# A fifth conditioning chunk requested two products later, and the branch stage of a two-layer trunk in another order

## The edit

GpSimd asks for the fifth conditioning chunk when all eight products of the first four are done, instead of six. The filler at the start goes from three and five calls to two and two. In the branch stage o_b is turned ahead of the scan's last output; the filler there becomes one call of six; the six branch products are single calls, in turn with the turning of the next branch. ScalarE and VectorE follow: one more weight unit is split in step 7 of the scan, the last merge gate moves ahead of the last step, and gating goes by halves.

```diff
@@ -629,7 +629,7 @@
                     dst, i, _ = mod_place(q, k)
                     if isinstance(q, int) and q == FIRST_MOD:
 
-                        pool.wait_ge(s_macc, KD - 2)
+                        pool.wait_ge(s_macc, KD)
                     else:
                         pool.wait_ge(s_macc, products_before(q) - KD + k + 2)
                     if isinstance(q, int) and q == LATE_MOD and i == 2:
@@ -979,6 +979,8 @@
                     nc.scalar.activation(dst, banks(3)[:, (r % 2) * P:(r % 2) * P + P], ACT.Copy).then_inc(s_oe, 1)
 
                 for i in range(NA):
+                    if i == NA - 1:
+                        merge_done(11)
                     for r in [r for r, (q, _) in enumerate(ROUNDS) if q == i]:
                         if ROUNDS[r][1] == 0 and i + 1 < NA:
                             decay(i + 1)
@@ -993,11 +995,11 @@
                         log_part_hi(2)
                     if i == HEADS_STEP:
                         head_deviation(2 * l + 1)
+                    if i < 8:
+                        sp_.upto(base + 2 * N_WIN + 4 + i + 3, end)
                     if i < 7:
-                        sp_.upto(base + 2 * N_WIN + 4 + i + 3, end)
                         merge_done(4 + i)
                 out_taken(NR - 1)
-                merge_done(11)
 
 
                 def branch_hi(bi):
@@ -1008,12 +1010,12 @@
                         group_hi(group_bank(g + i), x_hi[:, at:at + 512])
 
                 branch_hi(0)
+                sp_.upto(base + 33, end)
+                head_deviation(2 * l + 2)
                 branch_hi(1)
-                sp_.upto(base + 30 + 3, end)
-                head_deviation(2 * l + 2)
-                sp_.upto(base + 32 + 3, end)
+                sp_.upto(base + 35, end)
                 branch_hi(2)
-                sp_.upto(base + 34 + 3, end)
+                sp_.upto(base + 37, end)
 
                 for i in range(4):
                     g = g_layer + 21 + i
@@ -1536,7 +1538,7 @@
                     if i == HEADS_STEP:
 
                         heads(o_a, gate_g, 0)
-                    if i < 7:
+                    if i < 8:
                         sp_.upto(base + 2 * N_WIN + 4 + i + 3, end)
 
 
@@ -1549,9 +1551,9 @@
                     for i in range(2):
                         low_group(g_layer + 15 + 2 * bi + i, 4 + 2 * bi + i, (bi % 2) * 1024 + i * 512)
 
-                def gated(bi):
+                def gated(bi, halves=(0, 1)):
                     b = BRANCHES[bi]
-                    for n in range(2):
+                    for n in halves:
                         c = 15 + 2 * bi + n
                         dve.wait_ge(s_used, base + 30 + 2 * bi + n + 1)
                         if bi == 0 and n == 0:
@@ -1573,14 +1575,16 @@
                                     ch.link(ins)
 
                 branch_low(0)
+                heads(o_c, gate_h, 1)
+                gated(0, (0,))
                 branch_low(1)
-                sp_.upto(base + 30 + 3, end)
-                heads(o_c, gate_h, 1)
-                gated(0)
-                sp_.upto(base + 32 + 3, end)
+                sp_.upto(base + 34, end)
+                gated(0, (1,))
+                gated(1, (0,))
                 branch_low(2)
-                gated(1)
-                sp_.upto(base + 34 + 3, end)
+                sp_.upto(base + 35, end)
+                gated(1, (1,))
+                sp_.upto(base + 37, end)
                 gated(2)
 
                 for i in range(4):
@@ -1964,7 +1968,7 @@
             busy_x(2)
             norm_group(0, 2, 0)
             norm_group(0, 2, 1)
-            busy_x(3)
+            busy_x(2)
             pe.wait_ge(s_macc, KD)
             for half in range(2):
                 for c in (half, 2 + half):
@@ -1984,7 +1988,7 @@
                     norm_group(2 * l, g_layer, 1)
                 before = as_groups_come(2 * l, g_layer)
                 if l == 0:
-                    busy_x(5)
+                    busy_x(2)
                 else:
                     busy(0, 7)
 
@@ -2173,10 +2177,6 @@
                             out_of(r - 1)
                     if i < 8:
                         merge(4 + i)
-                busy_cross(10, NR)
-                out_of(NR - 1)
-
-
                 def branch(bi):
                     b = BRANCHES[bi]
                     src = [o_a, o_b, o_c][b]
@@ -2184,29 +2184,32 @@
                         pe.wait_ge(s_heads, 2 * l + (1 if b == 0 else 2))
                     stage_groups(g_layer + 15 + 2 * bi, src)
 
-                def branch_product(bi):
-                    pe.wait_ge(s_free, g_layer - 1 + 15 + 2 * bi + 2)
-                    for n in range(2):
-                        c = 15 + 2 * bi + n
-                        if c == 15:
-                            pe.wait_ge(s_eva, 30 * l + 30)
-                            pe.wait_ge(s_oe, NR * l + NR)
-                        elif bi > 0:
-                            pe.wait_ge(s_evd, 12 * l + 2 * (2 * (bi - 1) + n + 1))
-                        left = lambda k, t: (x_hi[:, (bi % 2) * 1024 + k * SEQ + t * P:(bi % 2) * 1024 + k * SEQ + t * P + P],
-                                             x_lo[:, (bi % 2) * 1024 + k * SEQ + t * P:(bi % 2) * 1024 + k * SEQ + t * P + P])
-                        product(pe, Unit(base + 30 + 2 * bi + n), left, [ps[:, pair(c) + t, :] for t in range(NT)], N,
-                                True, True, 0)
-
-                pe.wait_ge(s_mask, NR * l + NR)
+                def branch_product(bi, n):
+                    c = 15 + 2 * bi + n
+                    if n == 0:
+                        pe.wait_ge(s_free, g_layer - 1 + 15 + 2 * bi + 2)
+                    if c == 15:
+                        pe.wait_ge(s_eva, 30 * l + 30)
+                    elif c == 16:
+                        pe.wait_ge(s_oe, NR * l + NR)
+                    elif bi > 0:
+                        pe.wait_ge(s_evd, 12 * l + 2 * (2 * (bi - 1) + n + 1))
+                    left = lambda k, t: (x_hi[:, (bi % 2) * 1024 + k * SEQ + t * P:(bi % 2) * 1024 + k * SEQ + t * P + P],
+                                         x_lo[:, (bi % 2) * 1024 + k * SEQ + t * P:(bi % 2) * 1024 + k * SEQ + t * P + P])
+                    product(pe, Unit(base + 30 + 2 * bi + n), left, [ps[:, pair(c) + t, :] for t in range(NT)], N,
+                            True, True, 0)
+
                 branch(0)
-                busy(6, 12)
+                busy_cross(6, NR)
+                out_of(NR - 1)
+                branch_product(0, 0)
                 branch(1)
-                branch_product(0)
-                busy(6, 11)
+                branch_product(0, 1)
+                branch_product(1, 0)
                 branch(2)
-                branch_product(1)
-                branch_product(2)
+                branch_product(1, 1)
+                branch_product(2, 0)
+                branch_product(2, 1)
 
                 for i in range(4):
 
```

## The program it belongs to

```python
mod = einsum('bd,lde->lbe', silu(c), w_mod) + b_mod          # 12 chunks of 512 columns per layer
h = rms_norm(x, g0) * (1 + sc_a) + sh_a
parts = split(h @ w_in)                                      # 9 chunks of columns
o_a = rms_norm(chunk_scan(q, k, v, log_a)) * silu(gate)      # gated linear attention, 4 heads
o_b = sliding_window_attention(...)                          # 8 query heads, 2 key heads
o_c = rms_norm(chunk_scan(q, k, v, log_f)) * silu(gate)      # second scan, 4 heads
gates = sigmoid(h @ w_merge + b_merge)                       # 3 x 1024 columns
merged = sum(gates[b] * (o[b] @ w_branch[b]) for b in range(3))
x = x + g_a * rms_norm(merged @ w_out, g1)
```

## Where the time went without the edit

| what | before |
|---|---|
| median of 3 runs | 2001.17 us |
| profiled execution: its own time | 2002.69 us |
| profiled execution: span in the trace | 2001.0 us |
| TensorE (PE) busy | 1919.8 us, 96% |
| VectorE (DVE) busy | 1627.7 us, 81% |
| ScalarE (ACT) busy | 1173.2 us, 59% |
| DMA in the first slice of 50 us | 340 GB/s |
| chain that ended last: PE, DVE, ACT, issue, DMA | 79%, 12%, 4%, 3%, 1% |

### Profiler output for the unedited kernel

The page is one execution under the profiler, slowest core; times in us unless marked ns, Lnnn a source line. Parts: engine busy times, 40 slices in busy tenths (PEclk is TensorE's granted clock), DMA queues, the critical chain, the costliest instruction groups (busy, mean ns, idle before and its releaser), DMA issues.

```text
span 2001.0 us, 25418 instructions
## 1 busy us (share of the span) xinstructions
PE 1919.8 (96%) x9142; PEld 1540.6 (77%) x9166; DVE 1627.7 (81%) x1427; ACT 1173.2 (59%) x1046; POOL 112.6 (6%) x133
## 2 busy tenths in 40 slices
PE   4999998999999999999899999999999999999997
PEld 2787786688876677867578888888888888888885
DVE  5875788778767846888698989989899898998987
ACT  2655443443336455434466777767677677776775
POOL 0100120011101100120000000000000000000000
PEclk9999999999999899999999999999999999999999
DMA  9873323568856742214599999999999999999993
GB/s 340 270 259 107 106 85 105 190 236 292 302 199 213 262 149 85 85 43 148 190 331 344 361 354 353 364 345 359 355 349 367 345 359 353 349 366 348 365 362 148
DMA packets 237033, 527.48 MB, mean 264 GB/s; under 512 B 13038, under 2 KB 37783, under 8 KB 236968
## 3 DMA queue, kind: packets, MB, share of 16 engines
q1 hardware_dynamic: 224328, 480.69, 67.4%
q0 software_dynamic: 12640, 45.91, 6.6%
HBM read 524.47 MB, written 2.10 MB: 263 GB/s over the span
## 4 chain that ended last, share of the span: by engine, by line
PE 79%; DVE 12%; ACT 4%; issue 3%; DMA 1%; DVEq 0%; SPq 0%; ACTq 0%
PE ps L2295 30%; PE ps L424 21%; PE ps L2310 13%; PE ps L2139 3%; PE ps L1905 3%; DVE mem L1160 2%; DVE w_lo L394 2%; DVE w_lo L361 1%; PE ps L2264 1%; PE ps L2318 1%; PE ps L2281 1%; ACT w_hi L357 1%; ACT w_hi L390 1%; DMA ring<-in_w_in_dram 1%; DVE mem L1492 1%
## 5 line engine op out<-in xcount | busy, mean ns | idle before, releaser
L361 DVE TENSOR_TENSOR w_lo<-ring,w_hi 128x2048 fp32r<-128x2048 f32 x168 | 384.8, 2290 | 65.9 <-ACT w_hi L357 65.2
L357 ACT ACTIVATE w_hi<-ring 128x2048 fp32r<-128x2048 f32 x168 | 322.3, 1919 | 180.7 <-PE ps L2295 129.9
L361 DVE TENSOR_TENSOR w_lo<-mem,w_hi 128x2048 fp32r<-128x2048 f32 x168 | 383.2, 2289 | 36.6 <-ACT w_hi L357 35.6
L357 ACT ACTIVATE w_hi<-mem 128x2048 fp32r<-128x2048 f32 x168 | 321.6, 1919 | 95.4 <-PE ps L2295 56.3
L2295 PE MATMUL ps<-w_hi,x_hi 128*128 128x512 f32 x896 | 356.7, 398 | 4.2 <-DVE w_lo L361 2.1
L2295 PE MATMUL ps<-w_hi,x_lo 128*128 128x512 f32 x896 | 349.8, 390 | 0.0
L2295 PE MATMUL ps<-w_lo,x_hi 128*128 128x512 f32 x896 | 349.0, 389 | 0.0
L424 PE MATMUL ps<-w_hi,x_hi 128*128 128x512 f32 (+1 forms) x816 | 326.7, 400 | 7.5 <-DVE x_lo L1220 5.3
L394 DVE TENSOR_TENSOR w_lo<-ring,w_hi 128x2048 fp32r<-128x2048 f32 (+1 forms) x113 | 253.7, 2252 | 80.6 <-ACT w_hi L390 80.4
L424 PE MATMUL ps<-w_hi,x_lo 128*128 128x512 f32 (+1 forms) x816 | 317.6, 389 | 0.0
L424 PE MATMUL ps<-w_lo,x_hi 128*128 128x512 f32 (+1 forms) x816 | 317.5, 389 | 0.0
(11 more groups left out here) (308 smaller groups left out, 2172.7 us busy)
## 6 DMA issues: line engine op xcount, KB each, us to landing
ring<-in_moe_w_up_dram SPq DMA_DIRECT2D x111, 1024.0 KB, 6.6
mem<-in_moe_w_gate_dram SPq DMA_DIRECT2D x110, 1024.0 KB, 5.8
mem<-in_moe_w_down_dram SPq DMA_DIRECT2D x57, 1024.0 KB, 5.5
ring<-in_moe_w_down_dram SPq DMA_DIRECT2D x55, 1024.0 KB, 5.7
mem<-in_w_mod_dram POOLq DMA_DIRECT2D x80, 512.0 KB, 5.5
ring<-in_w_in_dram SPq DMA_DIRECT2D x68, 512.0 KB, 5.0
ring<-in_w_merge_dram SPq DMA_DIRECT2D x48, 512.0 KB, 4.6
ring<-in_w_branch_dram SPq DMA_DIRECT2D x24, 512.0 KB, 4.6
```

What stands on the lines that cost most here:

```text
L357: nc.scalar.activation(w_hi[:, u.half, :], moe_ring[u.slot], ACT.Copy).then_inc(s_hi, 1)
L361: nc.vector.tensor_tensor(w_lo[:, u.half, :], moe_ring[u.slot], w_hi[:, u.half, :].bitcast(F32), ALU.subtract).then_inc(s_lo, 1)
```

## A guess before measuring

The prediction asked what TensorE waits for at the head and in each layer's tail. From 2001.2 us it took 4 for the head and 6.5 for both layers: about 1991 us, range 1985 to 1997; faster 0.86.

## Timing with the edit

Run time stayed within half a per cent, down by 0.45%.

| what | before | after |
|---|---|---|
| median of 7 runs each, side by side | 1999.79 us (1998.10 to 2003.12) | 1990.10 us (1989.26 to 1994.81) |
| ratio of the runs, 95% interval | 1 | 0.9955 (0.9943 to 0.9968) |
| profiled execution: its own time | 2002.69 us | 1990.10 us |
| profiled execution: span in the trace | 2001.0 us | 1987.3 us |

The kernel is 0.45% faster, some 9 us of 2000. The two traces lie 13.7 us apart, more than the medians (9.7 us), so not all that separates the traces belongs to the change.

The account below looks back on a forecast made before the run.

Parts of the forecast that it names:

- The head: Start of kernel: later chunk request lets the first w_in unit land 4 to 5 us sooner; 4 us counted.
- The filler: Start of kernel: 8 matmuls fewer only keep the filler from standing in the new start's way; no separate gain.
- The scan: Scan: VectorE splits unit 31, 2.2 us against 0.82 idle before the next mask; scan ends about 1.4 us later.
- The branch stage: Tail of each layer: earlier first branch product and dropped filler gain 3 to 3.7 us, 6 to 7 together.
- 1.5 us of earlier start: Branch stage: first branch product, with operands turned ahead, starts near 322.4 instead of about 323.9 us.
- 2.8 us of filler and wait: Branch stage: the 2.3 us filler of 334.83 goes, with the 0.5 us wait behind it.
- The forecast's worst case: Without fillers TensorE idles, clock falls, VectorE comes late: 3 us per layer, 2 at head, 2004 us; slower 0.05.
- the woven order: Branch stage: VectorE's splits and gatings, woven between the products, just keep up, by 0.3 us in two places.

## Afterwards

### Why the total came out as forecast, though two of its terms did not

The forecast was 1991 us, 10.5 us below before; the kernel takes 1990.1 us, a ratio of 0.9955 (0.9943 to 0.9968). The gain at the head was forecast rightly; the shorter filler and the branch stages were not, and that the total met the forecast is in part luck.

**The main cause** is two independent gains. The late request for the fifth conditioning chunk brings the first weight unit in 4.45 us sooner (40.56 to 36.11 us), and 3.7 us of that stay. The reordered branch stage gives 1.3 us in layer 0 and 2.3 us in layer 1. With the request and the starting filler alone changed the shift was 3.9 us and stayed 3.9 us until the scan, with nothing gained in the branch stages; with only the chunk asked for early again the head's gain fell to 0.9 us and the branch stages kept 1.3 and 1.8 us. No run took the branch stage apart, so how its gain divides among the order, the filler left out and the gating by halves is not shown.

**The head: right in mechanism and size.** The forecast said that the chunk's 2.1 MB stood in the way of the first weight unit, and 4 to 5 us of earlier landing, of which it counted 4; measured 4.45, of which 3.7 stay. In all five executions with the late request ScalarE starts on that unit between 34.8 and 36.1 us, in the two with the early one at 39.9 and 40.6; the gain at the third unit lies between 3.0 and 4.9 us in the four that have the short filler too. The Trainium skill says the same of the queues (DMA: Bandwidth & Descriptors, Issuing engines are not separate DMA queues): transfers started by different engines run on the same 16 DMA engines and interleave. The trace agrees: moving GpSimd's request from 27.26 to 36.14 us moved the landing of SyncE's unit by 4.45 us.

**The filler: failed.** The forecast said that the shorter filler "only keeps the filler from standing in the new start's way". With less filler ahead of the column sums (TensorE's sums for the first conditioning chunks) TensorE ran them at the lower of its two levels, 1.2 GHz: granted clock 0.50 from 36 to 46 us, 6.99 us for the sums instead of 3.73, and the filler behind them slow too. So the first product started only 2.7 us earlier, 1.9 us behind its last operand, the low part of the activations (ready at 43.64): the filler stood in its way after all. With the longer filler put back, and the late request kept, the sums took 3.73 us again. The first product then started 1.6 us behind that operand (0.7 to 1.9 us with the shorter filler), but the third weight unit came 19.7 us behind the first one's landing, against 20.2 to 21.5 us in four executions with the shorter filler. That is one execution with the longer filler, so the size of the loss is not settled. In the traced execution of the change 3.7 us were kept in spite of the late start, because the slow matmuls that used to lie in the first product (0.63 us each, from 49.06 on before) were over by then.

**The scan: right in its term, but not all of it.** Splitting one more weight unit on VectorE inside the scan was to cost 1.4 us; in both layers VectorE's mask behind it (that of round 12 of 16) came 1.3 us later against the stages before it. The forecast did not count that TensorE's idle stretch behind that mask would grow from 1.67 to 2.83 us, after which the granted clock fell in layer 0. Moving the split behind the scan gave the 1.3 us back, but another wait of 0.98 us for a weight split took its place.

**The branch stage: mis-sized.** Forecast 3 to 3.7 us per layer, measured 1.3 and 2.3. (The two parts that it named, 1.5 us of earlier start and 2.8 us of filler and wait, add to 4.3 us; the turning that now stands between two products takes back 0.8 us of that.) The term that failed is the clock, put at nothing here. The forecast's worst case, in part, came true: where the change left TensorE idle, the clock fell. The idle stretch of 2.18 us ahead of the first branch product was followed by slow matmuls (0.63 us, the 1.2 GHz level), and its 24 matmuls took 7.2 us instead of 5.6: 1.6 us in each layer. The idle stretch of 2.83 us inside the scan, which the early split widens, did it too in layer 0: 0.9 us. With these added back, layer 0 comes to 3.8 us and layer 1 to 3.9, just above the size forecast. The other four executions of the reordered branch stage, treated alike, give 3.7 to 3.9 us in every layer. VectorE kept up with the woven order, as forecast. Nine matmuls of filler in the 2.18 us removed the slow stretch in both layers; the gains became 2.9 us in layer 0 and 2.5 us in layer 1, the rest lying in low-clock stretches of the scans. The timed runs were no faster for it (0.9961 against 0.9955). The Trainium skill (TensorE: Matmul & The Clock Gate, What's actually happening) puts it as "the default state is throttled, and activity releases the throttle"; the trace agrees: the granted clock was 0.72 in the six microseconds from 318 us on, behind the idle stretch, and 1.00 there with the nine matmuls in it.

**Why the total still fits.** The terms that were measured add to 3.7 + 1.3 + 2.3 = 7.3 us, not 10.5. The two traces differ by 13.7 us, and 6.3 of these lie in work that the change leaves alone: 1.6 us in the attention of layer 0 and 4.7 us in w_in of layer 1, where the profiled execution of the kernel before ran longer at the low clock. Such stretches come and go between executions: a later one in w_in of layer 1, worth 3.3 us, is in five of the seven traces taken. How much of the 9 us between the timed runs comes from them was not settled: their interval, 6.4 to 11.4 us, holds both 7.3 and 10.5. The kernel with only the head changed (0.9984, 0.9972 to 0.9996) and the one with all but the late request (0.9985, 0.9973 to 0.9997) multiply to 0.997, against 0.9955; their intervals leave room for the rest to be chance. The lower clock is not a matter of the traced execution alone. The mean granted clock was 0.989 over seven runs of the change and 0.992 over 31 of the kernel before, and among these 31 a run with 0.001 less was some 1.2 us longer. By an estimate from these numbers the change loses about 3 us to the clock, and at an equal clock its gain of some 8.4 us (by the means of these runs, which were not timed side by side) would be near 11.5 us, about what 3.7, 3.8 and 3.9 us add to.

### What to carry to other kernels

Before a deferred or early transfer is judged by its size, look at which load lands late because of it; here 2 MB asked for at the wrong moment cost 3.7 us at the start. When work is reordered to shorten a wait, price the idle stretch that takes the place of filler as well: here two idle microseconds cost 1.6 more in the product behind them. And follow the shift from mark to mark through two traces, so that gains in work that the change doesn't touch are not booked to it.

### What was not expected of the hardware

The granted clock fell shortly after quite short idle stretches. Of eight branch stages that began after 2.18 us without work (0.85 us idle and four short matmuls stand right ahead of that), seven had a low stretch right behind the start of the product, and of eight scans with the 2.83 us gap, seven had one at it. Where the branch stage had its filler, in four stages of unchanged order and two with nine matmuls put in, there was none. Where the gap in the scan was 1.67 us, in six scans, there was none. The low stretches inside the kernel gave away about 1.7 us each (windows of 2 us, one minus the granted clock, summed), or two, three or four times that; their number in work that no kernel here changed differed between executions, which goes with the scatter of the times.
